# State-space steps by pair of heads, with the two value products on the two column halves of TensorE

## The chip, the cores and the metric

The kernel runs on one core of one Trainium2 chip. The metric is the device time of one execution in microseconds (us). A core has TensorE (PE in the rows; its weight loads are listed apart as PEld), VectorE (DVE), ScalarE (ACT), GpSimd (POOL) and SyncE (SP), which issues the transfers. Each engine works through its own list of instructions in order and waits on semaphores that other engines raise.

## The reference, cut to what matters

The reference is a small language model of three layers on 512 tokens of width 1024. The second layer mixes the tokens with a state-space part. Written for one chunk of 512 tokens, with 8 heads of 64 channels in 2 groups, that part is, for head `h` of group `g`:

```python
xh = xs.reshape(b, s, SSM_GROUPS, SSM_HPG, SSM_HEADDIM)        # 2 groups x 4 heads x 64
a_cs = cumsum(dt * a)                                          # one decay per head
y[t, h] = sum over s <= t of
          exp(a_cs[t, h] - a_cs[s, h])                         # weights, per head
          * (c[t, g] . b[s, g])                                # scores, per group
          * (x[s, h] * dt[s, h])                               # values, 64 wide
y = y + d_skip * xh
y = rms_norm(y * silu(z), ssm_norm)
```

The reference computes this in chunks of 128 with a carried state; the kernel computes the sum over `s` directly, by tiles of 128 tokens `s`. The tile `j` (0 to 3) of `s` meets the tokens `t` from `128 j` on, so it is 512, 384, 256 or 128 columns wide.

## The kernel before

The whole program is written out by hand: for each engine a Python function issues its instructions in order, and counters turn names such as `("ssd", "p", n)` into semaphore values. The weights of all large products are streamed through a ring of six buffers in 333 units, each split by ScalarE and VectorE into a high and a low part; a product is then three matmuls (lines 383 to 385).

The state-space part is the function `ssd` of each engine. It goes over 32 steps `n`, before the change head by head and, within a head, over the four tiles `j`. A slot of the loop holds for step `n`, on TensorE: the decay exponents (lines 570 and 571, bf16, into bank 2 or 3), for one head of each group the scores (line 580, fp32, into bank 4 or 5), a piece of the product for the gate `z` (`z_piece`, lines 383 to 385, slots 0 to 27), and for step `n - 2` the value product (line 591, fp32). ScalarE turns the exponents into weights (`ssm_weights`, line 1303) and copies the scores to `kept` (line 1306); VectorE multiplies both into `ssm_p` (line 1958), which the value product streams. `ssm_weights` and `ssm_p` have three buffers each, so ScalarE waits for the product of step `n - 3` and VectorE for the value product of step `n - 3`.

The values of a head are 64 wide. Before, `xpad` holds for each head a stationary operand of 128 columns, of which the other head's 64 are zero (cleared by GpSimd at line 1649, filled by VectorE at line 2156 in two operations per pair). The value products of both heads of a pair are therefore full-width matmuls that add into one bank, eight of them per pair, and the bank (0 or 1) then holds 64 channels of each head. VectorE reads it at line 1971. Slots 7, 14, 21 and 28 also evacuate a unit of `z` (lines 1310 to 1316 on ScalarE, 1963 and 1967 on VectorE), with the split of a weight unit ahead of it (1066 and 1703).

After the last steps TensorE goes on with the output product `out1` (lines 383 to 385 with `whi` or `wlo` as moving operand), whose first matmuls wait for VectorE's low part of the operand (line 1981) and of the weights (1703). Some way into it stands the mean square over heads (line 620), on which ScalarE and VectorE build the norm that the rest of `out1` needs.

Of the kernel before, what the change touches and what calls it, by code (L numbers as in the profile page):

```python
# [13 lines left out]
P = 128  # L14
# [81 lines left out]
def build_program(nc, stream, params, brow, poolw, consts, xt, xn, gains, out, marks):  # L96
    with ExitStack() as ctx:
# [117 lines left out]
        xbc, ys = arena[:, 24:32, :], arena[:, 32:36, :]  # L215
        xpad = arena[:, 36:44, :].rearrange("p (t a) n -> p t (a n)", a=2).rearrange("p t (h d) -> p t h d", h=SSM_HEADS)
        pbuf = [arena[:, 44 + 2 * g:46 + 2 * g, :].rearrange("p a n -> p (a n)") for g in range(6)]
# [94 lines left out]
        def ml_p(n):  # L312
# [8 lines left out]
                     for x in range(2 * ML_SLOTS)]  # L321
# [6 lines left out]
        ssm_steps = [dict(h=h, j=j, sel=spread_rows(1, h), rows=parts(1, j)[0:72, j * P:], bias=small[:, 32 + j * 8 + h:33 + j * 8 + h], k=xbc[:, 4 + h // 4, j * P:(j + 1) * P],  # L328
                          q=xbc[:, 6 + h // 4, j * P:], v=xpad[:, j, h, :], num=h // 2 % 2, first=j == 0 and h % 2 == 0,
                          kept=arena[:, (50 if h < 4 else 12) + j, 0:SEQ - j * P], fresh=h % 4 == 0, at=(h // 4, j),  # L330
                          last=j == TILES - 1 and h % 2 == 1, out=h // 2)
                     for h in range(SSM_HEADS) for j in range(TILES)]
        SSM_SLOTS = len(ssm_steps) + 2
# [4 lines left out]
        def ssm_p(n):  # L338
            return arena[:, 47 + n % 3, 0:SEQ - ssm_steps[n]["j"] * P]

# [26 lines left out]
        def _(pe):  # L367
# [193 lines left out]
            def ssd():  # L561

                for n in range(SSM_SLOTS):
                    if n < len(ssm_steps):
# [9 lines left out]
                        if st["fresh"]:  # L574
                            b = 4 + n % 2
                            claim(b)
                            if st["j"] == 0:
                                pe.wait_ge(scalar_out, scalar_at.find("xbc", 4 + st["h"] // 4))
                                pe.wait_ge(scalar_out, scalar_at.find("xbc", 6 + st["h"] // 4))
                            m = nc.tensor.matmul(bank[b][:, 0:W], st["k"], st["q"], start=True, stop=True)  # L580
                            m.then_inc(tensor_out, tensor_at.next("ssd", "s", n))
                            reader[b] = (SCALAR, ("ssd", "kept", st["at"]))
                    for j, k in z_pieces.get(n, ())[:1]:
                        z_piece(j, k)
                    if n >= 2:
                        k, st = n - 2, ssm_steps[n - 2]
                        if st["first"]:
                            claim(st["num"])
                            pe.wait_ge(vector_out, vector_at.find("xp", st["out"]))
                        pe.wait_ge(vector_out, vector_at.find("ssd", "p", k))  # L590
                        m = nc.tensor.matmul(bank[st["num"]][:, st["j"] * P:], st["v"], ssm_p(k), start=st["first"], stop=st["last"])  # L591
                        m.then_inc(tensor_out, tensor_at.next("ssd", "pv", k))
                        if st["last"]:
                            reader[st["num"]] = (VECTOR, ("ssd", "fin", st["out"]))
# [462 lines left out]
        def _(act):  # L1057
# [234 lines left out]
            def ssd():  # L1292

                for n in range(SSM_SLOTS):
                    if n < len(ssm_steps):
# [8 lines left out]
                        if st["fresh"]:  # L1304
                            act.wait_ge(tensor_out, tensor_at.find("ssd", "s", n))
                            A(st["kept"], bank[4 + n % 2][:, 0:W], ACT.Copy).then_inc(scalar_out, scalar_at.next("ssd", "kept", st["at"]))
                    if n in z_evacuate:
# [313 lines left out]
        def _(pool):  # L1621
# [26 lines left out]
            nc.gpsimd.memset(arena[:, 44:56, :].rearrange("p (g a) n -> p g (a n)", a=2)[:, :, 0:16], 0.0).then_inc(gpsimd_out, gpsimd_at.next("pads1"))  # L1648
            nc.gpsimd.memset(arena[:, 36:44, :], 0.0).then_inc(gpsimd_out, gpsimd_at.next("values_clear"))
            residual(2, "ln1_1")  # L1650
# [42 lines left out]
        def _(dve):  # L1693
# [255 lines left out]
            def ssd():  # L1949

                for n in range(SSM_SLOTS):
                    if n < len(ssm_steps):
                        st = ssm_steps[n]
                        dve.wait_ge(scalar_out, scalar_at.find("ssd", "w", n))
                        dve.wait_ge(scalar_out, scalar_at.find("ssd", "kept", st["at"]))
                        if n >= 3:
                            dve.wait_ge(tensor_out, tensor_at.find("ssd", "pv", n - 3))
                        V.tensor_tensor(ssm_p(n), ssm_weights(n), st["kept"], ALU.mult).then_inc(vector_out, vector_at.next("ssd", "p", n))
# [156 lines left out]
            if True:  # L2115
# [34 lines left out]
                def scaled_values(c):  # L2150
                    dve.wait_ge(tensor_out, tensor_at.find("xt", c))
                    dve.wait_ge(gpsimd_out, gpsimd_at.find("values_clear"))
                    steps = small[:, 0:32].rearrange("p (t h) -> p t h", h=SSM_HEADS)
                    for e in range(2):
                        h, d = 2 * c + e, slice(64 * e, 64 * e + 64)
                        V.tensor_tensor(xpad[:, :, h, d], bank[4 + c % 2][:].rearrange("p (t d) -> p t d", t=TILES)[:, :, d], steps[:, :, h:h + 1].to_broadcast([P, TILES, 64]), ALU.mult).then_inc(vector_out, vector_at.next("xp", c))

# [425 lines left out]
```

## Time and profile before

| | before |
|---|---|
| median of 3 runs | 2242.77 us |
| lowest and highest | 2240.53 and 2244.98 us |
| profiled execution, its own time | 2243.9 us |
| profiled execution, its span | 2242.1 us |
| mean granted TensorE clock of the profiled execution | 0.992 |
| TensorE matmul busy | 2180.8 us (97%) |
| VectorE, ScalarE, GpSimd busy | 1300.5 (58%), 923.6 (41%), 106.2 us (5%) |
| the loop `ssd` and its surroundings | 757 to 823 us of the span |

Times in rows count from the start of the span. Matmuls overlap: a row of the timeline gives the start and the duration of a matmul with its filling and emptying, so what a matmul costs its followers is the distance from its start to the next start, not its duration. An fp32 matmul shows as two records (x2), one for each pass over its moving operand. "128\*128 128x512" is a weight tile of 128 rows by 128 columns and a moving operand of 512 columns; "128\*8" is a weight tile of 8 columns.

### The profile page before, as it was taken

The page shows a single profiled execution, that of the slowest core. Times are in us where ns is not written, and L with a number is a line of the kernel's source. Part 1 is how long each engine was busy: PE and PEld are TensorE (multiplying, and loading weights), DVE is VectorE, ACT ScalarE, POOL GpSimd, SP SyncE. Part 2 cuts the span into 40 slices and gives each one's busy share as a digit, 9 for nine tenths or more (in the row PEclk, how much of TensorE's full clock was granted, in tenths as well). Part 3 has the DMA queues.
Part 4 walks back from the last instruction along what each step waited for, and adds up shares of the span by engine and source line. Part 5 has one row for each costly group of instructions (what it writes and reads, how often), then busy time and mean ns, then how long its engine had stood idle before and what let it go on. Part 6 is the DMA issues. An engine that isn't in the chain of part 4 may idle for free.

```text
span 2242.1 us, 26904 instructions
## 1 busy us (share of the span) xinstructions
PE 2180.8 (97%) x10728; PEld 1779.5 (79%) x10736; DVE 1300.5 (58%) x1993; ACT 923.6 (41%) x1552; POOL 106.2 (5%) x125
## 2 busy tenths in 40 slices
PE   8999999999999999999999999999999899999998
PEld 7867788888888668888888987777787778888887
DVE  6355475556346657655534529746787656555534
ACT  4135553334334555333433524344445545333431
POOL 1000040000000003100000000000002410000000
PEclk9999999999999999999999999999999999999999
DMA  5212223333323203333332322202221012333332
GB/s 203 86 57 76 66 85 94 96 102 104 104 65 113 62 26 120 94 100 98 113 97 73 104 79 73 66 29 84 85 76 57 1 38 81 98 94 97 119 95 75
DMA packets 50667, 189.82 MB, mean 85 GB/s; under 512 B 5616, under 2 KB 5616, under 8 KB 49776
## 3 DMA queue, kind: packets, MB, share of 16 engines
q1 hardware_dynamic: 50544, 188.11, 26.9%
q8 instruction: 86, 1.41, 0.3%
q14 instruction: 37, 0.30, 0.0%
HBM read 185.99 MB, written 2.10 MB: 84 GB/s over the span
## 4 chain that ended last, share of the span: by engine, by line
PE 88%; DVE 7%; ACT 3%; issue 2%; DMA 1%; POOL 0%; DVEq 0%; ACTq 0%; POOLq 0%
PE bank L383 26%; PE bank L385 25%; PE bank L384 25%; PE bank L892 2%; PE bank L675 1%; PE bank L653 1%; DMA ring<-stream 1%; ACT whi L1066 1%; PE bank L511 1%; DVE small L1729 1%; PE bank L664 1%; PE bank L866 1%; PE bank L591 1%; DVE arena L1756 1%; DVE wlo L1703 0%
## 5 line engine op out<-in xcount | busy, mean ns | idle before, releaser
L383 PE MATMUL bank<-xs,whi 128*128 128x512 f32 (+2 forms) x1992 | 772.6, 388 | 9.8 <-DVE xs L2051 8.0
L385 PE MATMUL bank<-xs,wlo 128*128 128x512 f32 (+2 forms) x1992 | 751.6, 377 | 0.0
L384 PE MATMUL bank<-xs,whi 128*128 128x512 f32 (+2 forms) x1992 | 751.3, 377 | 0.0
L1703 DVE TENSOR_TENSOR wlo<-ring,whi 128x1024 fp32r<-128x1024 f32 x333 | 415.9, 1251 | 307.7 <-ACT whi L1066 307.4
L1066 ACT ACTIVATE whi<-ring 128x1024 fp32r<-128x1024 f32 x333 | 350.4, 1054 | 271.4 <-DMA ring<-stream 269.2
L383 PEld LDWEIGHTS bank<-xs,whi 128*128 128x128 f32 x1992 | 376.7, 189 | 89.4 <-DVE wlo L1703 8.1
L385 PEld LDWEIGHTS bank<-xs,wlo 128*128 128x128 f32 x1992 | 376.3, 189 | 70.0
L384 PEld LDWEIGHTS bank<-xs,whi 128*128 128x128 f32 x1992 | 377.0, 189 | 67.8 <-issue 3.3
L383 PE MATMUL bank<-whi,xs 128*128 128x512 f32 (+1 forms) x808 | 315.5, 391 | 5.6 <-DVE wlo L1703 5.6
L384 PE MATMUL bank<-wlo,xs 128*128 128x512 f32 (+1 forms) x808 | 312.6, 387 | 0.0
L385 PE MATMUL bank<-whi,xs 128*128 128x512 f32 (+1 forms) x808 | 312.5, 387 | 0.0
L1351 ACT ACTIVATE arena<-bank,par 128x512 f32<-128x512 f32 x132 | 103.0, 780 | 433.0 <-PE bank L385 433.0
L1994 DVE SCALAR_TENSOR_TENSOR arena<-bank,par,arena 128x511 f32<-128x511 f32 x132 | 98.8, 749 | 286.8 <-ACT arena L1351 286.8
L383 PEld LDWEIGHTS bank<-whi,xs 128*128 128x128 f32 x808 | 152.8, 189 | 37.8 <-DVE wlo L1703 7.4
L385 PEld LDWEIGHTS bank<-whi,xs 128*128 128x128 f32 x808 | 152.8, 189 | 31.0
L384 PEld LDWEIGHTS bank<-wlo,xs 128*128 128x128 f32 x808 | 152.9, 189 | 30.1 <-issue 0.2
L1996 DVE SCALAR_TENSOR_TENSOR arena<-bank,par,arena 128x510 f32<-128x510 f32 x132 | 98.8, 749 | 4.7
L1846 DVE SCALAR_TENSOR_TENSOR arena<-bank,par,arena 128x511 f32<-128x511 f32 (+2 forms) x96 | 71.8, 748 | 46.7 <-ACT arena L1512 36.2
L1640 POOL TENSOR_TENSOR arena<-arena 128x512 f32<-128x512 f32 x32 | 52.7, 1683 | 496.7 <-PE bank L511 304.6
L1203 ACT ACTIVATE arena<-bank,small 128x128 f32<-128x128 f32 (+3 forms) x64 | 33.8, 528 | 70.9 <-DVE small L1863 70.7
L1863 DVE TENSOR_REDUCE small<-bank 128x1 f32<-128x128 f32 (+3 forms) x64 | 31.2, 488 | 48.6 <-PE bank L655 44.5
L1512 ACT ACTIVATE arena<-bank,par 128x512 f32<-128x512 f32 x24 | 16.5, 688 | 87.5 <-PE bank L385 87.5
(331 smaller groups left out, 1918.1 us busy)
## 6 DMA issues: line engine op xcount, KB each, us to landing
ring<-stream SPq DMA_DIRECT2D x333, 512.0 KB, 3.6
arena<-gains SPq DMA_DIRECT2D x5, 1024.0 KB, 5.7
arena<-xt SPq DMA_DIRECT2D x4, 512.0 KB, 6.3
arena<-xn SPq DMA_DIRECT2D x1, 2048.0 KB, 7.7
out<-arena SPq DMA_DIRECT2D x4, 512.0 KB, 2.6
con<-consts SPq DMA_DIRECT2D x1, 744.0 KB, 11.4
arena<-brow SPq DMA_DIRECT2D x1, 512.0 KB, 12.2
par<-params SPq DMA_DIRECT2D x1, 407.5 KB, 7.9
```

Source lines behind the costliest of these rows:

```text
L383: nc.tensor.matmul(out, ah, bh, start=first, stop=False)
L384: nc.tensor.matmul(out, ah, bl, start=False, stop=False)
L385: return nc.tensor.matmul(out, al, bh, start=False, stop=last)
L892: m = nc.tensor.matmul(tile(b)[0:rows, hh, 0:n], l(hh), r(hh), start=True, stop=True)
L1066: A(whi[:, v % SLOTS, :], ring[:, v % SLOTS, :], ACT.Copy).then_inc(whi_done, 1)
L1203: A(st["ps"][:, 0:W], bank[2 + n % 3][:, 0:W], ACT.Exp, bias=small[:, 200 + n % 4:201 + n % 4], accum_out=small[:, 204 + n % 4:205 + n % 4 ...
L1351: A(acc[:, s, :], bank_of(up, j)[:], ACT.Identity, bias=col(cols, 4 * j + 3), scale=col(cols, 4 * j + 2)).then_inc(scalar_out, scalar_at.n ...
L1640: nc.gpsimd.tensor_tensor(XT[:, tt, h], XT[:, tt, h], GB[:, i, h], op).then_inc(gpsimd_out, gpsimd_at.next("gained" if i == 0 else "shifte ...
L1703: V.tensor_tensor(wlo[:, v % SLOTS, :], ring[:, v % SLOTS, :], whi[:, v % SLOTS, :], ALU.subtract).then_inc(wlo_done, 1)
L1846: STT(dst[:, shift:], u[:, 0:SEQ - shift], w, dst[:, shift:], ALU.mult, ALU.add).then_inc(vector_out, vector_at.next())
L1994: STT(acc[:, s, 1:], u[:, 0:SEQ - 1], col(cols, 4 * j + 1), acc[:, s, 1:], ALU.mult, ALU.add).then_inc(vector_out, vector_at.next())
L1996: STT(acc[:, s, 2:], u[:, 0:SEQ - 2], col(cols, 4 * j), acc[:, s, 2:], ALU.mult, ALU.add).then_inc(vector_out, vector_at.next("conv", l, j))
```

## The change

- The steps run by pair of heads `c`, then tile `j`, then head of the pair. Step `n` is now head `2c + n % 2` of tile `n // 2 % 4`.
- The values lie side by side without zeros (`xv`, 4 chunks in place of 8). VectorE fills a pair with one operation; GpSimd's clearing of 4096 columns goes.
- The value products of a pair are issued together in each odd slot from 3 on, for steps `n - 3` and `n - 2`: the even head on weight columns 0 to 63 and bank partitions 0 to 63, the odd head on columns and partitions 64 to 127. One semaphore step, on the second, stands for both.
- `ssm_p` has four buffers, and VectorE waits for the value product of step `n - 4`. The banks of the scores go by `n // 2 % 2`.

TensorE's list at the start of the loop, slots 1 and 2 (line 570 opens a slot with its exponents, 580 is the scores, 383 to 385 a piece of `z`). Before:

```order
L570 MATMUL bank3<-arena 128x384
L571 MATMUL bank3<-mtb,idb 128x128
L580 MATMUL bank5<-arena 128x384
L383 MATMUL bank6<-xs,whi 128x512
L384 MATMUL bank6<-xs,whi 128x512
L385 MATMUL bank6<-xs,wlo 128x512
L570 MATMUL bank2<-arena 128x256
```

The same place of the changed kernel:

```order
L570 MATMUL bank3<-arena 128x512
L571 MATMUL bank3<-mtb,idb 128x128
L383 MATMUL bank6<-xs,whi 128x512
L384 MATMUL bank6<-xs,whi 128x512
L385 MATMUL bank6<-xs,wlo 128x512
L570 MATMUL bank2<-arena 128x384
L571 MATMUL bank2<-mtb,idb 128x128
L580 MATMUL bank5<-arena 128x384
```

The scores of the second tile have moved from slot 1 behind the opening of slot 2, and the exponents of slots 1 and 2 are 128 columns wider.

In the middle of the loop, TensorE before (line 591 is the value product):

```order
L591 MATMUL bank0<-arena 128x256
L570 MATMUL bank3<-arena 128x384
L571 MATMUL bank3<-mtb,idb 128x128
L383 MATMUL bank6<-xs,whi 128x512
L384 MATMUL bank6<-xs,whi 128x512
L385 MATMUL bank6<-xs,wlo 128x512
L591 MATMUL bank0<-arena 128x128
```

Two slots of the changed kernel (line 594 is now the value product, 64 rows of output each):

```order
L594 MATMUL bank0<-arena 64x128 x2
L570 MATMUL bank2<-arena 128x384
L571 MATMUL bank2<-mtb,idb 128x128
L383 MATMUL bank7<-xs,whi 128x512
L384 MATMUL bank7<-xs,whi 128x512
L385 MATMUL bank7<-xs,wlo 128x512
L570 MATMUL bank3<-arena 128x384
L571 MATMUL bank3<-mtb,idb 128x128
L383 MATMUL bank7<-xs,whi 128x512
L384 MATMUL bank7<-xs,whi 128x512
L385 MATMUL bank7<-xs,wlo 128x512
L594 MATMUL bank1<-arena 64x512 x2
```

Every second slot has no value product now, and the other has two, of half the width each in weight columns and of the same moving width.

At the last piece of `z` (slot 27), TensorE before (line 620 is the mean square):

```order
L385 MATMUL bank7<-xs,wlo 128x512
L591 MATMUL bank1<-arena 128x384
L570 MATMUL bank2<-arena 128x512
L571 MATMUL bank2<-mtb,idb 128x128
L591 MATMUL bank1<-arena 128x256
L570 MATMUL bank3<-arena 128x384
L571 MATMUL bank3<-mtb,idb 128x128
L591 MATMUL bank1<-arena 128x128
L620 MATMUL bank4<-arena,inv128 128x512
```

And in the changed kernel:

```order
L385 MATMUL bank7<-xs,wlo 128x512
L594 MATMUL bank1<-arena 64x512 x2
L570 MATMUL bank2<-arena 128x256
L571 MATMUL bank2<-mtb,idb 128x128
L570 MATMUL bank3<-arena 128x256
L571 MATMUL bank3<-mtb,idb 128x128
L594 MATMUL bank1<-arena 64x384 x2
L624 MATMUL bank4<-arena,inv128 128x512
```

Between the last piece of `z` and the exponents of slot 28 there are now two matmuls of 512 columns in place of one of 384, and the exponents of that slot are half as wide.

The diff, cut to its core:

```diff
-        xpad = arena[:, 36:44, :].rearrange("p (t a) n -> p t (a n)", a=2).rearrange("p t (h d) -> p t h d", h=SSM_HEADS)
+        xv = arena[:, 36:40, :]
...
-                          q=xbc[:, 6 + h // 4, j * P:], v=xpad[:, j, h, :], num=h // 2 % 2, first=j == 0 and h % 2 == 0,
+                          q=xbc[:, 6 + h // 4, j * P:], v=xv[:, j, 64 * h:64 * h + 64], num=h // 2 % 2, first=j == 0, side=slice(64 * (h % 2), 64 * (h % 2) + 64),
...
-                     for h in range(SSM_HEADS) for j in range(TILES)]
+                     for c in range(SSM_HEADS // 2) for j in range(TILES) for h in (2 * c, 2 * c + 1)]
...
-            return arena[:, 47 + n % 3, 0:SEQ - ssm_steps[n]["j"] * P]
+            return arena[:, (47, 48, 49, 54)[n % 4], 0:SEQ - ssm_steps[n]["j"] * P]
...
-                    if n >= 2:
-                        k, st = n - 2, ssm_steps[n - 2]
+                    if n % 2 and n >= 3:
+                        pair = [(n - 3, ssm_steps[n - 3]), (n - 2, ssm_steps[n - 2])]
+                        st = pair[0][1]
...
-                        pe.wait_ge(vector_out, vector_at.find("ssd", "p", k))
-                        m = nc.tensor.matmul(bank[st["num"]][:, st["j"] * P:], st["v"], ssm_p(k), start=st["first"], stop=st["last"])
-                        m.then_inc(tensor_out, tensor_at.next("ssd", "pv", k))
+                        for k, st in pair:
+                            pe.wait_ge(vector_out, vector_at.find("ssd", "p", k))
+                        for k, st in pair:
+                            m = nc.tensor.matmul(bank[st["num"]][st["side"], st["j"] * P:], st["v"], ssm_p(k), start=st["first"], stop=st["last"])
+                        m.then_inc(tensor_out, tensor_at.next("ssd", "pv", n - 2))
+                        tensor_at.mark("ssd", "pv", n - 3)
...
-            nc.gpsimd.memset(arena[:, 36:44, :], 0.0).then_inc(gpsimd_out, gpsimd_at.next("values_clear"))
...
-                        if n >= 3:
-                            dve.wait_ge(tensor_out, tensor_at.find("ssd", "pv", n - 3))
+                        if n >= 4:
+                            dve.wait_ge(tensor_out, tensor_at.find("ssd", "pv", n - 4))
...
-                    for e in range(2):
-                        h, d = 2 * c + e, slice(64 * e, 64 * e + 64)
-                        V.tensor_tensor(xpad[:, :, h, d], bank[4 + c % 2][:].rearrange("p (t d) -> p t d", t=TILES)[:, :, d], steps[:, :, h:h + 1].to_broadcast([P, TILES, 64]), ALU.mult).then_inc(vector_out, vector_at.next("xp", c))
+                    pair = steps[:, :, 2 * c:2 * c + 2].rearrange("p t (e a) -> p t e a", a=1).to_broadcast([P, TILES, 2, 64])
+                    V.tensor_tensor(xv[:, :, 128 * c:128 * c + 128].rearrange("p t (e d) -> p t e d", e=2), bank[4 + c % 2][:].rearrange("p (t e d) -> p t e d", t=TILES, e=2), pair, ALU.mult).then_inc(vector_out, vector_at.next("xp", c))
```

## Rows read from the trace of the kernel before

**Rows 1.** The page, part 4: the chain that ended last, by engine.

```profile
PE 88%; DVE 7%; ACT 3%; issue 2%; DMA 1%; POOL 0%; DVEq 0%; ACTq 0%; POOLq 0%
```

**Rows 2.** Stretches: busy us of PE, PEld, DVE, ACT, POOL; granted clock; DMA share; GB/s.

```profile
763.00:808.30 45.30, 45.16 (x206) 30.75 (x207) 23.71 (x43) 25.85 (x50) 0.00 (x0) 1.00 0.12 36
817.75:823.10 5.35, 5.35 (x14) 4.29 (x15) 5.32 (x8) 2.11 (x4) 0.00 (x0) 0.50 0.00 0
```

**Rows 3.** Timeline of PE in the loop: start, duration, what, [idle before].

```profile
776.37 0.38 PE L591 MATMUL bank<-arena 128*128 128x128 f32 x2
776.59 0.27 PE L570 MATMUL bank<-arena 72*128 72x256 bf16 x1
...
777.51 1.02 PE L591 MATMUL bank<-arena 128*128 128x512 f32 x2
778.37 0.22 PE L570 MATMUL bank<-arena 72*128 72x128 bf16 x1
778.43 0.22 PE L571 MATMUL bank<-mtb,idb 128*128 128x128 bf16 x1
...
779.24 0.81 PE L591 MATMUL bank<-arena 128*128 128x384 f32 x2
779.88 0.38 PE L570 MATMUL bank<-arena 72*128 72x512 bf16 x1
780.10 0.22 PE L571 MATMUL bank<-mtb,idb 128*128 128x128 bf16 x1
...
780.91 0.59 PE L591 MATMUL bank<-arena 128*128 128x256 f32 x2
781.34 0.33 PE L570 MATMUL bank<-arena 72*128 72x384 bf16 x1
```

**Rows 4.** Timeline of PE around a product with 8 weight columns.

```profile
1526.19 0.39 PE L385 MATMUL bank<-xs,wlo 128*128 128x512 f32 x1
1526.51 1.02 PE L630 MATMUL bank<-arena,con 128*8 128x512 f32 x2
1527.46 0.50 PE L383 MATMUL bank<-xs,whi 128*128 128x512 f32 x1
1527.80 0.39 PE L384 MATMUL bank<-xs,whi 128*128 128x512 f32 x1
```

**Rows 5.** Timeline of PE around a product with 128 weight columns.

```profile
828.58 0.39 PE L385 MATMUL bank<-whi,xs 128*128 128x512 f32 x1
828.80 1.02 PE L620 MATMUL bank<-arena,inv 128*128 128x512 f32 x2
...
829.90 0.40 PE L384 MATMUL bank<-wlo,xs 128*128 128x512 f32 x1
```

**Rows 6.** Timeline of PE at the opening of slot 2.

```profile
762.99 0.28 PE L570 MATMUL bank<-arena 72*128 72x256 bf16 x1 [0.39 <-ACT arena L1303]
```

**Rows 7.** Timeline of PE and ACT from the last piece of z.

```profile
808.29 0.81 PE L591 MATMUL bank<-arena 128*128 128x384 f32 x2
808.94 0.38 PE L570 MATMUL bank<-arena 72*128 72x512 bf16 x1
...
817.75 0.76 PE L383 MATMUL bank<-whi,xs 128*128 128x512 f32 x1 [1.70 <-DVE wlo L1703]
...
809.41 0.69 ACT L1303 ACTIVATE arena<-bank,small 128x512 f32<-128x512 f32 x1 [0.79 <-PE bank L571]
```

**Rows 8.** Groups by shape, ScalarE, 757 to 822 us: count, busy, mean ns, idle before.

```profile
L1303 ACT ACTIVATE arena<-bank,small 128x512 f32<-128x512 f32 x8 | 5.5, 686 | 5.2 <-PE bank L571 5.2
...
L1303 ACT ACTIVATE arena<-bank,small 128x256 f32<-128x256 f32 x8 | 3.8, 475 | 3.2 <-PE bank L571 3.2
L1303 ACT ACTIVATE arena<-bank,small 128x128 f32<-128x128 f32 x8 | 2.9, 366 | 6.5 <-PE bank L571 6.5
```

**Rows 9.** Timeline of POOL; line 2156: ns min/median/max, first and last start.

```profile
683.54 3.52 POOL L1649 MEMSET arena<- 128x4096 f32 x1
...
L2156 DVE TENSOR_TENSOR arena<-bank,small x8: 412/415/417, 743.4 to 760.5; 128x256 f32<-128x256 f32 x8
```

More of the change, by code:

```diff
@@ L328, in build_program @@
         ssm_steps = [dict(h=h, j=j, sel=spread_rows(1, h), rows=parts(1, j)[0:72, j * P:], bias=small[:, 32 + j * 8 + h:33 + j * 8 + h], k=xbc[:, 4 + h // 4, j * P:(j + 1) * P],
-                          q=xbc[:, 6 + h // 4, j * P:], v=xpad[:, j, h, :], num=h // 2 % 2, first=j == 0 and h % 2 == 0,
+                          q=xbc[:, 6 + h // 4, j * P:], v=xv[:, j, 64 * h:64 * h + 64], num=h // 2 % 2, first=j == 0, side=slice(64 * (h % 2), 64 * (h % 2) + 64),
                           kept=arena[:, (50 if h < 4 else 12) + j, 0:SEQ - j * P], fresh=h % 4 == 0, at=(h // 4, j),
-                          last=j == TILES - 1 and h % 2 == 1, out=h // 2)
-                     for h in range(SSM_HEADS) for j in range(TILES)]
+                          last=j == TILES - 1, out=h // 2)
+                     for c in range(SSM_HEADS // 2) for j in range(TILES) for h in (2 * c, 2 * c + 1)]
         SSM_SLOTS = len(ssm_steps) + 2
@@ L574, in ssd @@
                         if st["fresh"]:
-                            b = 4 + n % 2
+                            b = 4 + n // 2 % 2
                             claim(b)
@@ L1305, in ssd @@
                             act.wait_ge(tensor_out, tensor_at.find("ssd", "s", n))
-                            A(st["kept"], bank[4 + n % 2][:, 0:W], ACT.Copy).then_inc(scalar_out, scalar_at.next("ssd", "kept", st["at"]))
+                            A(st["kept"], bank[4 + n // 2 % 2][:, 0:W], ACT.Copy).then_inc(scalar_out, scalar_at.next("ssd", "kept", st["at"]))
                     if n in z_evacuate:
@@ L2151, in scaled_values @@
                     dve.wait_ge(tensor_out, tensor_at.find("xt", c))
-                    dve.wait_ge(gpsimd_out, gpsimd_at.find("values_clear"))
                     steps = small[:, 0:32].rearrange("p (t h) -> p t h", h=SSM_HEADS)
-                    for e in range(2):
-                        h, d = 2 * c + e, slice(64 * e, 64 * e + 64)
-                        V.tensor_tensor(xpad[:, :, h, d], bank[4 + c % 2][:].rearrange("p (t d) -> p t d", t=TILES)[:, :, d], steps[:, :, h:h + 1].to_broadcast([P, TILES, 64]), ALU.mult).then_inc(vector_out, vector_at.next("xp", c))
+                    pair = steps[:, :, 2 * c:2 * c + 2].rearrange("p t (e a) -> p t e a", a=1).to_broadcast([P, TILES, 2, 64])
+                    V.tensor_tensor(xv[:, :, 128 * c:128 * c + 128].rearrange("p t (e d) -> p t e d", e=2), bank[4 + c % 2][:].rearrange("p (t e d) -> p t e d", t=TILES, e=2), pair, ALU.mult).then_inc(vector_out, vector_at.next("xp", c))
                 for j in range(8):
```

## The prediction

> **What bounds the kernel now.** I read the chain of waits first: TensorE holds 88% of it [rows 1], so an edit in this loop counts as far as it moves TensorE. Then the stretches: from 763.0 to 808.3 us, slots 2 to 27 of the loop, TensorE is busy for 45.16 of 45.30 us, ScalarE for 25.85 and VectorE for 23.71 [rows 2]. The reader is to see one full engine and two that are little more than half full. Then TensorE's timeline on both sides of that stretch. Its start is not set by TensorE: the exponents of slot 2 wait until 762.99 for ScalarE's first weights, line 1303 [rows 6]. Its end is followed by a stretch in which ScalarE and VectorE are late: the first matmul of `out1` at 817.75 waited 1.70 us for line 1703 [rows 7]. The granted clock there fell to 0.50, the lower of the two levels, after TensorE had stood waiting, and was still there from 817.75 to 823.10 [rows 2].
>
> **What a value product costs now.** From its start to the next start it takes 0.86 us at 512 columns (777.51 to 778.37), 0.64 at 384, 0.43 at 256 and 0.22 at 128 [rows 3]: 2.15 us a head, 17.2 us for eight. Each consists of two passes, so a pass over 512 columns takes 0.43 us. A product with only 8 weight columns takes as long: 0.95 us with its changeover [rows 4]. The time goes with the streamed columns, so a weight tile of half the width saves nothing by itself. After the change 32 products of the same moving widths remain. Only streaming both halves at the same time can gain.
>
> **The terms, on the profiled execution (span 2242.1, its own time 2243.9 us).**
>
> *The order.* The opening of slot 2 stays at 762.99, because ScalarE's table and first weights set it. Between there and the last piece of `z` (808.29, [rows 7]) one value product of 512 columns falls out, since the pair of slot 27 comes after that piece: -0.86. One product of scores, 384 columns, fp32 like the value product of that width, falls in, because it has moved from slot 1 to slot 2: +0.64. The exponents there are 384 columns wider in total; 512 columns take 0.22 us and 128 take 0.06 [rows 3], so +0.17. Together -0.05 us.
>
> *The changeover.* The loop's other matmuls use all 128 weight columns. Before this change a narrow product stands between such matmuls elsewhere: from line 385 to the second matmul after it takes 1.61 us (1526.19 to 1527.80, [rows 4]), with a product of full width in its place 1.32 (828.58 to 829.90, [rows 5]). Of the 0.29 us difference, 0.10 lies ahead of the narrow product (0.32 against 0.22 to its start), 0.09 behind it (0.95 against the 0.86 of [rows 3]) and 0.10 behind the first full one. Twelve pairs lie before the last piece of `z`. Ten are followed by bf16 exponents, whose weights load in less time; I take 0.19 for each. Two (slots 7 and 21) are followed by a piece of `z`: 0.29. Together +2.5 us; at 0.29 for all it would be 3.5. This agrees with the Trainium skill, "TensorEngine Tiling (Array Packing)", section Tiling Modes, which says that a change of the tiling mode drains the engine; it is the rule that speaks against this change.
>
> *The two halves at once.* No row shows matmuls on both halves. At one end the four passes of a pair follow one another, as line 591's do now: gain nothing. At the other end each pass runs beside its counterpart: half of the 2.15 us a head is gained, 6.4 us over the three pairs of heads that lie before the last piece of `z`. I take the middle: the two passes of one half use the same weight columns and follow each other, and the odd head's first pass, issued third, runs beside the even head's second. Three passes of four remain, as far as starts keep the order of the list, which they do in every row read. That gives 2.15 / 2 = 1.07 us a pair of heads, -3.2 us for three. The Trainium skill, "TensorE: Matmul & The Clock Gate", Part 3, says that matmuls on different tiles of the array overlap but start in program order, which is this middle; by the factor of two that the tiling page's table of theoretical speedups gives, the sum would be the far end.
>
> *The tail.* From the last piece of `z` to the exponents of slot 28 it is 0.65 us now (808.29 to 808.94). It becomes 0.10 + three passes of 0.43 + 0.09 = 1.47, so +0.82. These exponents are 256 columns wide in place of 512: -0.11. ScalarE starts on them at 809.41, and from there its work and VectorE's lead to the start of `out1`. On that way step 28's weights take 475 in place of 686 ns and step 30's 366 in place of 475 [rows 8]: -0.32. Together +0.4 us.
>
> *The last pair* stands between products of `out1`, where TensorE is the bound: 0.29 for the changeover, and three passes of 128 columns, 0.32, in place of 0.22; at the lower clock twice this difference, 0.2. Together +0.5 us.
>
> *At nothing.* The clearing on GpSimd (3.52 us at 683.54, [rows 9]) ends at 687, long before the first fill at 743.4. The fill of a pair goes from two operations of 415 ns to one of twice the elements; VectorE has room, and the wait for the last fill falls in a start that ScalarE sets. Four buffers in place of three: VectorE's step `n` now waits for a pair issued one slot earlier at least and has until slot `n + 2` or `n + 3`; behind the waiting instruction stand the `z` operations of slots 7, 14 and 21, and then ScalarE's weights of step `n + 3`. With ScalarE and VectorE at some 60% of the loop I cost these waits at nothing; without that cover, one multiplication late per pair would cost up to its 0.7 us.
>
> Sum: -0.05 + 2.5 - 3.2 + 0.4 + 0.5 = +0.15, so 2244.05 us for an execution like the profiled one. That one was 1.1 us above the median of the runs shown, 2242.77; on the median it is 2242.9 us. What `out1` adds behind its start follows TensorE (the mean square, line 620, is in its list), so the shift stays to the end.
>
> **The rivals.**
>
> 1. *The halves follow each other.* For it: every pair of passes in the trace does, and both halves stream from the same 128 rows. Against it: they use other weight columns and other partitions of the bank. The 3.2 us go; the tail grows by one more pass, 0.43, the last pair by 0.2: -0.05 + 2.5 + 0.82 + 0.72 = +4.0 us, 2246.8.
>
> 2. *The halves follow each other, and going from one to the other costs what going in and out does.* Place: between the two products of a pair. Price: 14 further changeovers of 0.19 us before `out1`'s products run free (twelve, one in the tail, one in the last pair), +2.7 on the first rival's 4.0: +6.7 us, 2249.5. It decides from the first pair on, whatever the rest does. For it: the 0.32 us ahead of a narrow product [rows 4]. Against it: that was a change of the tile's width, and here the width stays.
>
> 3. *The halves run fully beside each other.* -0.05 + 2.5 - 6.4 and a tail that is 0.43 shorter than forecast, the last pair at 0.29: -3.7 us, 2239.1. Against it: the third matmul would have to start before the second.
>
> 4. *ScalarE and VectorE become the bound of the loop.* Their 25.85 and 23.71 us would have to fill some 44; the pairs alternate a short slot (about 0.9 us, 778.37 to 779.24 in [rows 3]) with a long one, but two steps stand between. Not likely; with two such waits of the 0.7 us in each `z` evacuation, 4.2 us on three, it would end near 2247 on the median.
>
> Beside each case stands the clock. The stretch at half rate from 817.75 lasts 5.35 us and costs half of that, 2.7 us [rows 2]; after the change TensorE's waits before it lie otherwise (the value products of steps 26 to 29 come closer together), and it may be shorter or longer by up to as much.
>
> **How the numbers follow.** The forecast holds 0.50, the first rival 0.25, the second 0.08, the third 0.13, the fourth and the unforeseen 0.04. A measurement of this kernel can tell some 0.2% from no change, 4.5 us, so the limits are 2238.3 and 2247.3. Slower: of the forecast, a twentieth by the clock (0.025), of the first rival, two fifths (0.10), most of the second (0.07): 0.20 with a little of the rest. Faster: of the third, a third (0.045), a twentieth of the forecast, and something unforeseen: 0.11. No change: 0.69. The forecast's own range with the changeover at 0.19 or 0.29 for all and the clock's 2.7 us either way is 2240 to 2246.5. The range of 8 in 10 takes in the third rival and the first with part of the clock's share: 2238.3 to 2248.3.
>
> **What would show it.** In the timeline of the changed kernel the starts of a pair of 512 columns: 0.43 us apart between the first two, then the third within some 0.05 us of the second (forecast), 0.43 behind it (first rival), or 0.5 and more (second); the first and third nearly together for the third rival. From the last pass of `z` to the first of a pair 0.32 us, and the same excess behind the pair. The last piece of `z` 0.8 us earlier against the opening of slot 2 than now (45.3 us). `out1` starting some 9.9 us behind that piece in place of 9.46. What would make it wrong: a pair's pass that takes another time than 0.43 us, value products that wait for VectorE within slots 3 to 27, or a stretch at the lower clock inside the loop.

## The result, and the profile after

| | before | after |
|---|---|---|
| median of 20 runs each, taken together | 2243.66 us | 2240.69 us |
| lowest and highest | 2237.61 and 2247.84 us | 2236.67 and 2244.29 us |
| profiled execution, its own time | 2243.9 us | 2244.29 us |
| profiled execution, its span | 2242.1 us | 2242.5 us |
| slot 2 of the loop to the mean square of the norm | 65.81 us | 62.85 us |

The changed kernel takes 0.9984 of the time before, 95% interval 0.9977 to 0.9992. That is 3.0 us, or 0.16%: small, but the interval leaves out 1. The forecast was no change, 2242.9 us. The time lies inside the range given; the forecast of the direction failed.

The gain is not one of the clock alone: at a mean granted clock of 0.991 the changed kernel's spans are 2239.2 to 2241.7 us (7 executions), those of the kernel before 2242.2 to 2245.0 us (19 executions, timed beside the experiments below).

The spans of the two profiled executions do not show the gain, and the one profiled after the change is the longest of its 20. So the first view to read is one by stretches. In it a row gives the stretch, its length, the busy time (and number of instructions) of TensorE, its weight loads, VectorE, ScalarE and GpSimd, and then the granted clock. The cuts are the opening of slot 2, the start of the last matmul of the last piece of `z`, the start of `out1` and the mean square. Before:

```profile
0.00:762.99 762.99, 743.71 (x3542) 602.35 (x3542) 428.49 (x641) 314.32 (x511) 37.30 (x28) 1.00 0.30 95
762.99:808.06 45.07, 44.93 (x205) 30.56 (x205) 23.55 (x42) 25.62 (x50) 0.00 (x0) 1.00 0.12 36
808.06:817.75 9.69, 5.98 (x24) 2.91 (x23) 5.89 (x10) 8.20 (x15) 0.00 (x0) 0.93 0.19 54
817.75:828.80 11.05, 11.05 (x38) 8.99 (x39) 5.53 (x8) 2.38 (x4) 0.00 (x0) 0.75 0.00 0
828.80:2242.10 1413.30, 1375.10 (x6923) 1134.67 (x6929) 837.02 (x1293) 573.10 (x976) 68.85 (x97) 0.99 0.26 81
```

The same stretches after:

```profile
0.00:764.89 764.89, 745.50 (x3539) 604.08 (x3540) 428.70 (x637) 314.31 (x511) 33.86 (x27) 1.00 0.30 95
764.89:806.58 41.69, 41.69 (x205) 22.68 (x205) 23.07 (x42) 25.36 (x49) 0.00 (x0) 1.00 0.13 39
806.58:816.31 9.73, 4.75 (x24) 1.53 (x23) 6.11 (x12) 7.98 (x15) 0.00 (x0) 0.94 0.20 55
816.31:827.74 11.43, 11.43 (x40) 8.60 (x41) 5.61 (x8) 2.38 (x4) 0.00 (x0) 0.75 0.01 1
827.74:2242.50 1414.76, 1376.59 (x6923) 1135.96 (x6929) 836.87 (x1293) 573.04 (x976) 68.98 (x97) 0.99 0.26 81
```

The loop (second row) is 3.38 us shorter, from 45.07 to 41.69, and TensorE is busy in all of it, as in [rows 2]. The tail behind the last piece of `z` is 0.04 us longer, `out1` up to the mean square 0.38 us. The sum is -2.96 us in these two executions, which agrees with the medians. The parts that the change does not touch are longer in this one execution, by 1.90 us ahead and 1.46 us behind. Two stretches ahead of the loop show why such parts differ. Before:

```profile
255.00:261.00 6.00, 4.31 (x30) 3.76 (x30) 4.70 (x9) 5.20 (x12) 0.00 (x0) 1.00 0.00 0
710.00:730.00 20.00, 20.00 (x88) 16.19 (x87) 15.68 (x30) 7.58 (x10) 0.00 (x0) 0.91 0.28 79
```

After:

```profile
255.00:261.00 6.00, 4.32 (x23) 3.53 (x22) 5.44 (x11) 5.09 (x11) 0.00 (x0) 0.82 0.00 0
710.00:730.00 20.00, 20.00 (x90) 16.39 (x89) 15.54 (x30) 7.62 (x9) 0.00 (x0) 0.91 0.26 80
```

And experiment 2 below, which runs the changed kernel's program up to the loop:

```profile
255.00:261.00 6.00, 4.34 (x29) 3.80 (x30) 4.63 (x9) 5.20 (x12) 0.00 (x0) 1.00 0.00 0
710.00:730.00 20.00, 20.00 (x97) 16.29 (x96) 17.30 (x31) 9.10 (x12) 0.00 (x0) 1.00 0.33 93
```

The number to read is the clock, third from the right. Before it is below 1.00 in one of the two stretches, after in both, in experiment 2 in none, and slot 2 opens at 762.99, 764.89 and 761.09 us. The other profiled executions fall into the same three groups: one stretch, 763.06 us (experiment 1); both, 764.90 (experiment 5); none, 760.93, 760.89 and 761.49 (experiments 3, 4 and 6). Experiments 2 to 6 all run the changed kernel's program up to the loop, and yet fall into two of the groups. So the 1.90 us ahead go with the clock that an execution was granted; nothing shows that they come from the change. From here on stretches are compared and not spans.

From here `S` is the second row: the opening of slot 2 to the last matmul of the last piece of `z`. Lines have moved: the value product is line 594 (591 before), the weights' exponential 1307 (1303), the multiplication 1961 (1958), the split of `wlo` 1706 (1703). TensorE's timeline around pairs of 128, 512 and 384 columns, then the ones that answer to [rows 7]; columns are start, duration, what, and idle time before with what ended it:

```profile
777.13 0.40 PE L385 MATMUL bank<-xs,wlo 128*128 128x512 f32 x1
777.45 0.44 PE L594 MATMUL bank<-arena 128*64 128x128 f32 x4
777.83 0.34 PE L570 MATMUL bank<-arena 72*128 72x384 bf16 x1
...
779.57 0.40 PE L385 MATMUL bank<-xs,wlo 128*128 128x512 f32 x1
779.90 1.08 PE L594 MATMUL bank<-arena 128*64 128x512 f32 x4
780.91 0.28 PE L570 MATMUL bank<-arena 72*128 72x256 bf16 x1
...
782.53 0.40 PE L385 MATMUL bank<-xs,wlo 128*128 128x512 f32 x1
782.86 0.87 PE L594 MATMUL bank<-arena 128*64 128x384 f32 x4
783.66 0.23 PE L570 MATMUL bank<-arena 72*128 72x128 bf16 x1
...
806.58 0.40 PE L385 MATMUL bank<-xs,wlo 128*128 128x512 f32 x1
806.90 1.08 PE L594 MATMUL bank<-arena 128*64 128x512 f32 x4
807.91 0.28 PE L570 MATMUL bank<-arena 72*128 72x256 bf16 x1
...
816.31 0.76 PE L383 MATMUL bank<-whi,xs 128*128 128x512 f32 x1 [3.87 <-DVE wlo L1706]
```

The row to read is 779.90. It stands for four passes (x4), two of each head, and the next instruction starts 1.01 us later. One head alone took 0.86 us there [rows 3]. Two heads now cost what one did plus 0.15 us, and there are 0.33 us from the start of line 385 to the pair in place of the usual 0.23. At 384 columns it is 0.80 us in place of 0.64, at 128 it is 0.38 in place of 0.22. The row at 816.31 shows TensorE waiting 3.87 us in the tail where it waited 1.70 before [rows 7]. Most of that growth comes with the order, as experiment 1 has a wait of 3.42 us there. Over the whole tail TensorE is busy 1.23 us less (5.98 to 4.75) and the stretch is 0.04 us longer: what it saved there it stands idle.

In the chain of waits the value product has dropped from 1% (line 591) to 0% (line 594). The lines of the page are the largest groups of all engines in the chain, before and then after:

```profile
PE bank L383 26%; PE bank L385 25%; PE bank L384 25%; PE bank L892 2%; PE bank L675 1%; PE bank L653 1%; DMA ring<-stream 1%; ACT whi L1066 1%; PE bank L511 1%; DVE small L1729 1%; PE bank L664 1%; PE bank L866 1%; PE bank L591 1%; DVE arena L1756 1%; DVE wlo L1703 0%
```

```profile
PE bank L383 26%; PE bank L385 25%; PE bank L384 25%; PE bank L896 2%; PE bank L679 1%; PE bank L657 1%; ACT whi L1070 1%; PE bank L511 1%; PE bank L668 1%; PE bank L870 1%; DMA ring<-stream 1%; DVE small L1732 1%; DVE wlo L1706 0%; PE bank L594 0%; PE bank L780 0%
```

### The profile page after: what moved, and what is told of

It is laid out like the page before. It is cut to its first block, busy times and chain, and to the rows that moved or that the text cites. A ratio compares the mean times of both kernels' runs of the same rounds, so it can differ in the third digit from the quotient of the medians.

```text
span 2242.5 us, 26911 instructions
## 1 busy us (share of the span) xinstructions
PE 2180.0 (97%) x10728; PEld 1772.8 (79%) x10736; DVE 1300.4 (58%) x1989; ACT 923.1 (41%) x1552; POOL 102.8 (5%) x124
## 4 chain that ended last, share of the span: by engine, by line
PE 89%; DVE 6%; ACT 3%; issue 1%; DMA 1%; POOL 0%; DVEq 0%; ACTq 0%; POOLq 0%
PE bank L383 26%; PE bank L385 25%; PE bank L384 25%; PE bank L896 2%; PE bank L679 1%; PE bank L657 1%; ACT whi L1070 1%; PE bank L511 1%; PE bank L668 1%; PE bank L870 1%; DMA ring<-stream 1%; DVE small L1732 1%; DVE wlo L1706 0%; PE bank L594 0%; PE bank L780 0%
```

## The experiments

The theory after the result: the two halves run beside each other with both passes of each, and going into the narrow tiles and out of them costs some 0.25 us a time. The rivals: the gain comes from the order, from the joint issue or from the fourth buffer; or only the odd head's first pass runs beside the even head's second. The table gives for each kernel the three stretches of its one profiled execution, read as above, in us, and its ratio to the kernel before in runs taken beside it. Each diff below is against the changed kernel and cut to the parts of lines that matter.

| kernel | S | last piece of z to out1 | out1 to mean square | sum | ratio (95%) |
|---|---|---|---|---|---|
| before | 45.07 | 9.69 | 11.05 | 65.81 | |
| after | 41.69 | 9.73 | 11.43 | 62.85 | 0.9984 (0.9977 to 0.9992) |
| 1 order alone | 44.88 | 10.34 | 10.87 | 66.09 | 0.9999 (0.9987 to 1.0011) |
| 2 same half | 48.03 | 10.59 | 10.58 | 69.20 | 1.0017 (1.0005 to 1.0029) |
| 3 apart | 52.12 | 9.73 | 11.08 | 72.93 | 1.0029 (1.0017 to 1.0040) |
| 4 four together | 40.50 | 8.69 | 10.84 | 60.03 | 0.9976 (0.9965 to 0.9987) |
| 6 three buffers | 41.68 | 9.73 | 11.05 | 62.46 | 0.9981 (0.9971 to 0.9992) |

### 1. The order without the halves

```diff
-        xv = arena[:, 36:40, :]
+        xpad = arena[:, 36:44, :].rearrange("p (t a) n -> p t (a n)", a=2).rearrange("p t (h d) -> p t h d", h=SSM_HEADS)
...
-matmul(bank[st["num"]][st["side"], st["j"] * P:], st["v"], ssm_p(k), start=st["first"], stop=st["last"])
+matmul(bank[st["num"]][:, st["j"] * P:], st["v"], ssm_p(k), start=st["first"] and st["h"] % 2 == 0, stop=st["last"] and st["h"] % 2 == 1)
```

> The order by pairs, the issue of a pair together and the four buffers are kept; the values are the padded ones of the kernel before again (full-width value products into the whole bank, the clearing and the two fills too). S is the time from the opening of slot 2 to the start of the last matmul of the last piece of z: 45.07 us before (762.99 to 808.06), 41.69 after (764.89 to 806.58). Theory (the gain of the changed kernel is the two halves running side by side, both passes of each): nothing of it is left here, S = 45.07 - 0.05 = 45.0, and the tail is longer by up to 1 us, since two products of 512 columns stand between the last piece of z and the exponents of slot 28; the whole time is 0 to 1 us above the kernel before. Rival (the gain comes from the order, the joint issue or the fourth buffer): S near 41.7 and the time some 3 us below the kernel before.

Measured: S = 44.88 us, and 2244.04 us against 2243.53 of the kernel before, timed beside it.

```profile
763.06:807.94 44.88, 44.88 (x205) 29.64 (x206) 23.02 (x42) 25.56 (x49) 0.00 (x0) 1.00 0.13 36
807.94:818.28 10.34, 6.04 (x25) 3.19 (x23) 6.16 (x12) 7.99 (x15) 0.00 (x0) 0.89 0.18 52
```

The order, the joint issue and the fourth buffer gain 0.19 us in the loop (0.05 of TensorE's work, from 44.93 to 44.88, and the 0.14 that it stood idle before) and lose 0.65 in the tail, where two products of 512 columns now stand ahead of the exponents. The whole gain of the changed kernel needs the halves.

### 2. Both products on the same half

```diff
-side=slice(64 * (h % 2), 64 * (h % 2) + 64),
+side=slice(0, 64),
...
-ssm_p(k), start=st["first"], stop=st["last"])
+ssm_p(k), start=st["first"] and st["h"] % 2 == 0, stop=st["last"] and st["h"] % 2 == 1)
```

> As the changed kernel, but both products of a pair go to the same half: weight columns 0 to 63 and partitions 0 to 63 of the bank, adding into each other, so that the other half of the output is not computed. The widths, the changes of weight tile and the order stay. Theory (halves side by side, 0.25 us for going into the narrow tiles and out of them per pair): the two products follow each other, a pair of 512 columns takes 1.72 + 0.25 us in place of 1.11, S = 45.0 + 12 x 0.25 = 48.0 and the time 3 to 4.5 us above the kernel before. Rival (narrow weight tiles save time by themselves, or the joint issue does): S near 41.7. Second rival (going from one product to the next narrow one costs as much as going in and out): S near 51.

Measured: S = 48.03 us, 2246.63 us against 2243.53.

```profile
809.12 0.40 PE L385 MATMUL bank<-xs,wlo 128*128 128x512 f32 x1
809.45 1.93 PE L594 MATMUL bank<-arena 128*64 128x512 f32 x4
811.31 0.28 PE L570 MATMUL bank<-arena 72*128 72x256 bf16 x1
```

The pair of 512 columns takes 1.86 us (809.45 to 811.31), where it takes 1.01 on two halves. That is 2 x 0.86 + 0.14, so the second product of the pair pays nothing for being narrow, and 0.14 us is left for the way out. Against experiment 1, which has full-width tiles in the same order, S is 3.15 us longer: 0.26 us for each of the 12 goings in and out. Against the changed kernel it is 6.34 us longer: that is what the other half is worth, and the prediction's far end was 6.4. The narrow tiles alone make the kernel slower.

### 3. Every narrow product by itself

```diff
-                    if n % 2 and n >= 3:
-                        pair = [(n - 3, ssm_steps[n - 3]), (n - 2, ssm_steps[n - 2])]
+                    if n >= 2:
+                        k, st = n - 2, ssm_steps[n - 2]
...
+                        m.then_inc(tensor_out, tensor_at.next("ssd", "pv", k))
```

> As the changed kernel, but each narrow product stands in a slot of its own, two slots behind its step, as the value products before did; so no two of them can run side by side, and each goes into the narrow tile and out of it. 25 products lie before the last piece of z. Theory (0.25 us for each going in and out, whichever half): S = 45.07 + 0.8 for the order (scores and wider exponents behind the opening of slot 2) + 25 x 0.25 = 52.1, and the time 7 to 9 us above the kernel before. With the 0.19 that the prediction took for most: 50.6. With 0.29: 53.1. Rival (what a pair costs beside its streaming is not a change of tile width but lies between the two products): S near 46.

Measured: S = 52.12 us, 2249.39 us against 2243.53. The sum of the three stretches is 7.1 us above before.

```profile
807.08 0.40 PE L385 MATMUL bank<-xs,wlo 128*128 128x512 f32 x1
807.40 0.43 PE L591 MATMUL bank<-arena 128*64 128x128 f32 x2
807.77 1.13 PE L620 MATMUL bank<-arena,inv 128*128 128x512 f32 x2
808.73 0.38 PE L570 MATMUL bank<-arena 72*128 72x512 bf16 x1
...
810.97 0.40 PE L385 MATMUL bank<-xs,wlo 128*128 128x512 f32 x1
811.30 1.07 PE L591 MATMUL bank<-arena 128*64 128x512 f32 x2
812.30 0.34 PE L570 MATMUL bank<-arena 72*128 72x384 bf16 x1
```

Here one can read the price in its parts. Ahead of the narrow product: 0.32 us (807.08 to 807.40) in place of 0.23, so 0.09. The product itself: 0.37 us at 128 columns (807.40 to 807.77) in place of 0.22 and 1.00 at 512 in place of 0.86, so 0.14 to 0.15. Where a full fp32 product follows (line 620 at 807.77), it takes 0.96 us in place of 0.86, another 0.10; where bf16 exponents follow, nothing.

The weight loads (PEld) beside the second group of rows show one thing that differs:

```profile
810.74 0.19 PEld L385 LDWEIGHTS bank<-xs,wlo 128*128 128x128 f32 x1
811.30 0.19 PEld L591 LDWEIGHTS bank<-arena 128*64 128x64 f32 x2 [0.36 <-DVE arena L1970]
812.30 0.10 PEld L570 LDWEIGHTS bank<-arena 72*128 72x128 bf16 x1 [0.81 <-issue]
```

The load for line 385 starts 0.23 us ahead of its matmul (810.74 and 810.97). The load for the narrow product and the one for the exponents behind it start together with their matmuls, at 811.30 and 812.30. Whether the price is this late loading, or something else that goes with the change of width, no run here tells apart.

Against experiment 1, S holds one product of 512 columns more, 0.86 us, and 25 goings in and out; (52.12 - 44.88 - 0.86) / 25 = 0.255 us each. Median and stretches differ here, +5.9 against +7.1 us; both lie inside the interval (+3.8 to +9.0 us).

### 4. Four products together

```diff
-                    if n % 2 and n >= 3:
-                        pair = [(n - 3, ssm_steps[n - 3]), (n - 2, ssm_steps[n - 2])]
+                    if n % 4 == 1 and n >= 5:
+                        pair = [(k, ssm_steps[k]) for k in range(n - 5, n - 1)]
...
-            return arena[:, (47, 48, 49, 54)[n % 4], 0:SEQ - ssm_steps[n]["j"] * P]
+            return arena[:, (47, 48, 49, 54, 40, 41, 42, 43)[n % 8], 0:SEQ - ssm_steps[n]["j"] * P]
...
-                        if n >= 4:
-                            dve.wait_ge(tensor_out, tensor_at.find("ssd", "pv", n - 4))
+                        if n >= 8:
+                            dve.wait_ge(tensor_out, tensor_at.find("ssd", "pv", n - 8))
```

> As the changed kernel, but the products of two pairs (four steps) are issued together every fourth slot (5, 9, ... 33), from eight buffers. Theory (going into and out of the narrow tiles costs 0.25 us each time, and pairs that follow one another pay only about 0.05 between them): 6 goings in and out in place of 12 before the last piece of z, S = 41.69 - 6 x 0.2 = 40.5; behind that piece the exponents of slot 28 follow at once in place of 1 us later, so that out1 starts 0 to 1 us earlier against it. The time is 1 to 2 us below the changed kernel, some 4.5 us below the kernel before. Rival (each pair pays its own going in and out wherever it stands): S stays near 41.7. Second rival (the later issue makes VectorE or ScalarE wait for buffers): S above 41.7.

Measured: S = 40.50 us, 2237.49 us against 2243.53: 6.0 us below the kernel before, where some 4.5 were expected, and 2.8 us below the changed kernel by the sum of the stretches.

```profile
765.58 0.40 PE L385 MATMUL bank<-xs,wlo 128*128 128x512 f32 x1
765.91 1.72 PE L594 MATMUL bank<-arena 128*64 128x512 f32 x8
767.57 0.23 PE L570 MATMUL bank<-arena 72*128 72x128 bf16 x1
...
777.60 1.72 PE L594 MATMUL bank<-arena 128*64 128x512 f32 x8 [0.36 <-DVE arena L1962]
```

```profile
760.89:801.39 40.50, 40.14 (x205) 23.40 (x205) 23.14 (x42) 25.04 (x49) 0.00 (x0) 1.00 0.15 40
801.39:810.08 8.69, 3.77 (x21) 1.49 (x19) 6.00 (x11) 7.88 (x15) 0.00 (x0) 1.00 0.21 61
810.08:820.92 10.84, 10.84 (x44) 8.07 (x45) 5.61 (x8) 2.38 (x4) 0.00 (x0) 0.84 0.01 2
```

A row of eight passes, a pair of 512 columns and a pair of 384, lasts 1.66 us to the next start (765.91 to 767.57): 0.86 + 0.64 + 0.16. The second pair pays nothing. Six goings in and out fewer at 0.26 give about -1.6; a wait of 0.36 us for VectorE's multiplication (line 1962 here, the row at 777.60) takes part of it back, and -1.19 is measured. The tail is 1.04 us shorter; in it the exponents of slot 28 start 0.24 us behind the last matmul of `z` and not 1.33 us. The last row is 0.59 us shorter though more value products stand in it; its clock was 0.84 in place of 0.75. How much of that is the change's doing was not tried apart. This version beats the kernel before clear of noise. Against the changed kernel loop and tail together are 2.2 us shorter in one execution of each, but the two were not timed beside each other and their intervals overlap.

### 5. Heads of unequal width

```diff
-bank[st["num"]][st["side"], st["j"] * P:], st["v"], ssm_p(k),
+bank[st["num"]][st["side"], max(st["j"] * P, k % 2 * (2 + st["j"]) * P if st["j"] < 2 else 0):], st["v"], ssm_p(k)[:, (P * 2 if st["j"] < 2 else 0) * (k % 2):],
```

> One look. As the changed kernel, but the odd head of a pair leaves out columns at the first two tiles (it streams the last 256 of 512 and the last 128 of 384), so that the trace shows the two heads as rows of their own. The even head's passes take 0.43 us of streaming each at 512 columns, the odd head's 0.21. Theory (each half runs its own two passes and waits only for itself): both rows start within 0.02 us of each other, the odd row lasts about 0.6 us, as a product of 256 columns does alone, and the even row about 1.0. Rival (passes start in the order of a list in which the odd head's second stands behind the even head's second): the odd row lasts 0.2 us longer, about 0.8. Second rival (the third pass starts beside the second): the odd row starts 0.43 us behind the even one. In the changed kernel's records the starts stood at 779.90, 779.90, 780.38 and 780.38, which do not say whose the third is.

Measured, one execution (2240.71 us). TensorE's groups by shape of what runs in two stretches of the pair that starts at 779.88, the first from 779.88 to 780.08 and the second from 780.20 to 780.32; columns are count, busy, mean ns:

```profile
L594 PE MATMUL bank<-arena 128*64 128x512 f32 x1 | 0.6, 643 | 0.0
L594 PE MATMUL bank<-arena 128*64 128x256 f32 x1 | 0.4, 430 | 0.0
...
L594 PE MATMUL bank<-arena 128*64 128x256 f32 x2 | 0.6, 404 | 0.0
L594 PE MATMUL bank<-arena 128*64 128x512 f32 x1 | 0.6, 643 | 0.0
```

```profile
779.88 1.07 PE L594 MATMUL bank<-arena 128*64 128x512 f32 x4
780.88 0.28 PE L570 MATMUL bank<-arena 72*128 72x256 bf16 x1
```

In the first stretch one pass of each head is under way. By 780.32 both passes of the odd head (256 columns) have started, while the even head (512 columns) is still in its first. So the odd head's second pass does not wait for the even head's second: each half goes through its two passes by itself. The pair as a whole takes 1.00 us, about what it takes with equal widths (1.01), set by the longer head. The theory holds and both rivals fall.

### 6. Three buffers

```diff
-            return arena[:, (47, 48, 49, 54)[n % 4], 0:SEQ - ssm_steps[n]["j"] * P]
+            return arena[:, 47 + n % 3, 0:SEQ - ssm_steps[n]["j"] * P]
...
-                        if n >= 4:
-                            dve.wait_ge(tensor_out, tensor_at.find("ssd", "pv", n - 4))
+                        if n >= 3:
+                            dve.wait_ge(tensor_out, tensor_at.find("ssd", "pv", n - 3))
```

> As the changed kernel, but with three buffers for the values' weights, as before: VectorE's step waits for the value product of three steps ago, which for every second step is one issued a single slot earlier. The prediction costed the fourth buffer at nothing because VectorE and ScalarE are busy for some 60% of the loop. Theory (that cover holds): S = 41.7 and the time within 1 us of the changed kernel. Rival (the fourth buffer is what lets the pairs run without a wait): value products wait for VectorE in the loop, up to 0.7 us for each of 12 pairs, S up to 50 and the time up to 8 us above the changed kernel.

Measured: S = 41.68 us, 2239.09 us against 2244.80 of the kernel before, timed beside it.

```profile
761.49:803.17 41.68, 41.68 (x205) 22.68 (x205) 22.55 (x41) 25.34 (x49) 0.00 (x0) 1.00 0.13 39
```

TensorE is busy for all 41.68 us of the loop: no product waits. The fourth buffer is worth nothing here: S is 41.69 us with it.

## Why the prediction was wrong, step by step

The terms as forecast and as the runs give them, in us:

| term | forecast | measured | from |
|---|---|---|---|
| order, in S | -0.05 | -0.19 | experiment 1 less before |
| changeover, in S | +2.5 | +3.15 | experiment 2 less experiment 1 |
| two halves at once, in S | -3.2 | -6.34 | after less experiment 2 |
| tail | +0.4 | +0.04 | after less before |
| out1 with the last pair | +0.5 | +0.38 | after less before |
| sum | +0.15 | -2.96 | |

- **What bounds the kernel** held. TensorE is full in the loop before and after, and the loop's time moved with TensorE's work in each experiment. So the fourth rival, a loop bound by ScalarE and VectorE, did not come about.
- **"Only streaming both halves at the same time can gain"** held: experiments 1 and 2 change the order and the width and gain nothing or lose.
- **The two halves at once** is the step that failed. It forecast -3.2 us and -6.34 were measured. It took the middle between two far ends with the sentence that the odd head's first pass "runs beside the even head's second", "as far as starts keep the order of the list, which they do in every row read". All those rows were of full-width matmuls, which have nothing to run beside. Experiment 5 shows that on two halves the odd head's passes do not wait for the even head's. The Trainium skill, "TensorE: Matmul & The Clock Gate", Part 3, says that matmuls on different tiles overlap and that no matmul is reordered. The trace agrees on the overlap; on the order it does not, for passes of fp32 products: in experiment 5 the second pass of the odd head, which is issued last, has started by 780.32 us, when the second pass of the even head has not, and the measurement decides. The Trainium skill, "TensorEngine Tiling (Array Packing)", section Overview, gives a speedup of up to two for a dimension of at most 64. That is nearly met: 1.86 us on one half against 1.01 on two at 512 columns, 1.84 times.
- **The changeover** had the right kind and was too small by 0.65 us: 0.26 us a pair on average and not 0.19 for most. The 0.10 us ahead was right; the way out was read as 0.09 from the product with 8 weight columns [rows 4] and is 0.14 to 0.15 with 64 (experiment 3). The further 0.10 behind a full fp32 product was right. With these, ten pairs at 0.25 and two at 0.35 give 3.2, about what was measured. The Trainium skill, "TensorEngine Tiling (Array Packing)", section Tiling Modes, says that a change of the tiling mode drains the engine; the price of 0.26 us for both ways together fits with that, but no run shows the draining itself.
- **The order** was right: TensorE's work in S fell by the 0.05 us forecast. The other 0.14 are idle time of the loop before (45.07 us, of which 44.93 busy), which experiment 1 does not have.
- **The tail** was costed with three passes, 1.47 us from the last piece of `z` to the exponents of slot 28. In the row at 806.58 above, with the last matmul's 0.23 us, it is 1.10 us, 0.45 more than the 0.65 before. Less the 0.43 us of narrower work that the prediction subtracts this leaves 0.02, and `out1` starts 0.04 us later against that piece. Experiment 1, with four passes in a row, shows the other end: +0.65.
- **The last pair** cost 0.38 us with the mean clock at 0.75 in the stretch both times, near the 0.5 forecast.
- **At nothing** held for the fourth buffer by experiment 6. The other two, clearing and fill, were not tried apart; but slot 2 of the profiled changed kernel opens 6.04 us behind slot 0 (758.85 to 764.89), as before (756.95 to 762.99).
- **The rivals.** The third came true, with its -3.7 against -2.96 measured; nearly all of the difference is the changeover. The second falls with experiment 2, where going from one narrow product to the next costs nothing. It had been given 0.13 because "the third matmul would have to start before the second", an objection that rested on no row of two halves. Where two ends lie some four microseconds to either side of no change and no row shows the mechanism, the middle was not the likeliest case: it needed an assumption of its own.
- **The limit of 0.2%** for what can be told from no change was too wide for 20 runs of each kernel: 0.16% came out as a difference, and "no change" held most of the chances for that reason too.

## What to carry to other kernels

Two fp32 products on the two column halves of TensorE cost here the time of one and some 0.25 us for the way into narrow tiles and back. At 128 columns that eats the gain (0.48 us with the way in, in place of twice 0.22), at 512 it does not (1.11 in place of 1.72). So put as many narrow products behind one another as buffers allow, and watch the waits for their operands: the second pair of experiment 4 paid no way in, and the later issue cost one wait of 0.36 us in the loop. To size a term that no row of the trace shows, work out each mechanism by itself and give each its chance; a middle value is a mechanism too and needs its own evidence.

## What the runs showed of the hardware that was not expected

- The two passes of an fp32 product on one half run independently of those on the other: of heads with 512 and 256 columns, both passes of the shorter had started 0.44 us after the pair's start (779.88 to 780.32), with the longer still in its first.
- Work that TensorE is spared between waits can turn into idle time: in the tail it was busy for 5.98 us before, 4.75 after and 3.77 in experiment 4, and idle for 3.71, 4.98 and 4.92 us, while `out1` started 0.04 us later and 1.00 us earlier than before against the last piece of `z`.
- The same program up to the loop was granted full clock (1.00) in the stretches 255 to 261 and 710 to 730 us in experiments 2, 3, 4 and 6, and less in both in the changed kernel and experiment 5; the loop began at 760.9 to 761.5 us in the first case and at 764.9 us in the second. Two spans can hide a difference of 3 us in this way, which stretches show.
